# HGRN2 stage of a hybrid decoder layer on eight cores: where the chunk decay is applied, and the order of the work inside a head

## Chip, cores and metric

The kernel runs on all 8 cores of one Trainium2 chip. Each core has one prompt sequence of 2048 tokens and 16 of the 128 sample sequences of 4 tokens, 2112 token columns in all, and the whole set of weights. The metric is the device time in microseconds of the slowest core.

## What is computed

One layer: adaLN-modulated RMSNorm, a wide input projection, two parallel head groups (HGRN2 with 8 heads of 128x128 state, mLSTM with 4 heads of 256x256 state), then one output projection. The change is in the HGRN2 part:

```python
f = lb + (1.0 - lb) * sigmoid(hf); logf = log(f)
o_h, S_new = _hgrn2(hq, logf, hi, S_h, chunk)      # per head, k = 1 - f
y_h = _head_rms(o_h, hgrn_norm_g) * silu(hz)
# in one chunk, G = cumsum(logf) from the chunk's start:
A = einsum('bthk,btjhk,bjhk->bhtj', q, exp(G_t - G_j), k)   # t >= j
o = A @ v + (q * exp(G)) @ S
S_new = exp(G_L) * S + (k * exp(G_L - G)).T @ v
```

The kernel uses chunks of 128 tokens for the prompt (the recurrence is exact for any chunk) and one chunk of 4 tokens for each sample. With q~ = q exp(G) and k~ = k exp(-G), A is a plain product of q~ and k~, masked. The outputs are the new states, and the layer's output.

## The kernel before, in words

Every core runs four stages with a fence between them (`stage_end`): a prologue (norm, transposes, adaLN), the HGRN stage, the mLSTM stage with the output projection behind it. Each engine has its own hand-written program; semaphores join them, and every engine does its work in the order written.

The HGRN stage walks over NH = 40 units, five for each of 8 heads: four prompt units of 512 tokens (four chunks of 128) and one unit with the 64 sample tokens. `for n in range(NH + 2)` (L566 for TensorE, L702 ScalarE, L761 VectorE) is one slot per unit; below, slot 0 to 4 is u = n % 5. A slot holds, in TensorE's order:

- `t_work(n)`: gate projections (hf, hz) of units of the next head, two units in slot 0, one in slot 1, two in slot 2 (one of them the 64-column unit); L533;
- U of the unit before (L598): k-decayed^T v for its four chunks into the one PSUM bank bU; VectorE then forms the four states in S4 one after the other (L796, L799), ScalarE copies S4 to bf16 (L718) for the outputs;
- the unit's own projections hq (L533) and hi (L610), whose banks VectorE empties with q~ (L807) and v (L811);
- the sum of squares of unit n - 2 (L563), transposes of the decayed k into a bank (L619), VectorE's copy of it (L816);
- O of the unit before (L634, L637, samples L639, L641), then A of this unit (L649), which VectorE masks (L822, L824). ScalarE squares O (L730), VectorE multiplies it with the gate into mixT (L836).

The projections share a ring of four PSUM banks (bA to bD); use r waits until use r - 4 has been emptied (`h_bank_use`, `freed_by`, `pe_h_bank`).

The gate chain of a head: tanh and silu of hf and hz on ScalarE (L657, L660), logarithm (L667), cumulative sum by VectorE's scan (L743; units 0 and 1 in slot 2, units 2 to 4 at the end of slot 4 of the head before), exponentials exp(G), chunk decays eGL, exp(-G) (L674, L679, L681, L687) in two halves (tokens below and from 1024), and k~ by VectorE (L751). In slot 0 ScalarE's second-half exponentials stand ahead of the gates (`act_h`, L702 to L712). GpSimd makes kd = k~ exp(G_L) from it in two halves (`pool_h_kd`, L472, L476), which the transposes read.

The samples: their 16 old states of a head lie in Sin (1 MB). ScalarE copies them to bf16 (Sbb, L723) in slot 4, GpSimd spreads k over 16 masked copies (kexp, L511) and scales Sin by the decay (L513), TensorE makes the 16 products in four rounds of four through bU (`pe_h_round`, L551: round 0 and 1 in slot 0 of the next head, 2 and 3 in its slot 1), VectorE adds each round to Sin (L842). SP then stores Sin and loads the next head's (L431, L436).

The norm of a head's output: TensorE's sums of squares are copied and turned to a reciprocal root on ScalarE (L696, L690, L691), go to DRAM and come back broadcast over the partitions in five DMAs (L452), and GpSimd multiplies mixT by them in five pieces (L484).

## Time and profile before

| | us |
|---|---|
| median of 3 runs | 1125.03 |
| lowest, highest | 1121.63, 1177.17 |
| profiled execution, span of the slowest core | 1119.2 |
| spans of all 8 cores in it | 1105.9 to 1119.2 |
| busy in that span: PE, DVE, ACT, POOL | 880.0, 644.4, 472.9, 310.9 |

The profile is of one execution, on its slowest core (core 7). The span is from the first to the last instruction on that core; the page gives no other time for that execution. PE is TensorE, DVE VectorE, ACT ScalarE, POOL GpSimd, SP the queue that issues most DMAs. "<-" in brackets names what ended an engine's idle time. PEclk is the clock that TensorE was granted as a share of 2.4 GHz.

### The profile page before, as it was taken

The page shows a single profiled execution, that of the slowest core. Times are in us where ns is not written, and L with a number is a line of the kernel's source. Part 1 is how long each engine was busy: PE and PEld are TensorE (multiplying, and loading weights), DVE is VectorE, ACT ScalarE, POOL GpSimd, SP SyncE. Part 2 cuts the span into 40 slices and gives each one's busy share as a digit, 9 for nine tenths or more (in the row PEclk, how much of TensorE's full clock was granted, in tenths as well). Part 3 has the DMA queues.
Part 4 walks back from the last instruction along what each step waited for, and adds up shares of the span by engine and source line. Part 5 has one row for each costly group of instructions (what it writes and reads, how often), then busy time and mean ns, then how long its engine had stood idle before and what let it go on. Part 6 is the DMA issues. An engine that isn't in the chain of part 4 may idle for free.

```text
span 1119.2 us, 21175 instructions; the slowest of 8 cores (1105.9 to 1119.2 us)
## 1 busy us (share of the span) xinstructions
PE 880.0 (79%) x6698; PEld 496.3 (44%) x6698; DVE 644.4 (58%) x1294; ACT 472.9 (42%) x888; POOL 310.9 (28%) x440
## 2 busy tenths in 40 slices
PE   1277989586878686857499969986999699889997
PEld 1243646254445353535245535543455345434443
DVE  4264576656565656575136664675467546757555
ACT  3155445345353535342245544553455345522222
POOL 4132050505050505052413332322232323321000
PEclk9988889688989888978599999997999899989999
DMA  9971613231427142316412462353235345669543
GB/s 180 206 189 20 94 35 83 53 103 32 98 62 151 37 119 38 99 41 144 115 43 95 120 127 47 95 118 95 61 95 123 94 91 140 135 177 165 173 151 112
DMA packets 87320, 116.40 MB, mean 104 GB/s; under 512 B 7930, under 2 KB 67870, under 8 KB 86704
## 3 DMA queue, kind: packets, MB, share of 16 engines
q1 hardware_dynamic: 72624, 88.29, 28.2%
q0 software_dynamic: 13440, 26.24, 15.4%
q8 instruction: 61, 1.00, 0.4%
q10 hardware_dynamic: 1152, 0.52, 0.2%
q14 instruction: 43, 0.35, 0.1%
HBM read 105.46 MB, written 35.81 MB: 126 GB/s over the span
## 4 chain that ended last, share of the span: by engine, by line
PE 55%; DVE 12%; issue 11%; DMA 8%; ACT 8%; POOL 4%; POOLq 0%; DVEq 0%; SPq 0%; ACTq 0%
DVE arena L743 4%; DMA arena<-w_ada 4%; PE bC L1946 3%; PE bC L533 3%; PE bD L1946 3%; PE bD L533 3%; PE bA L1946 3%; PE bB L1946 2%; PE bB L533 2%; PE bA L1278 2%; PE bC L1278 2%; PE bD L1278 2%; PE bA L533 2%; DMA arena<-xp 2%; PE bUT L1392 2%
## 5 line engine op out<-in xcount | busy, mean ns | idle before, releaser
L472 POOL TENSOR_TENSOR mixT<-mixT,arena 128x1024 bf16<-128x1024 bf16 x16 | 37.4, 2339 | 237.2 <-DVE mixT L751 237.2
L1681 DVE SCALAR_TENSOR_TENSOR arena<-arena,gbc,bUT 128x514 f32<-128x514 f32 x60 | 44.9, 748 | 63.3 <-PE bUT L1371 63.3
L743 DVE TENSOR_TENSOR_SCAN arena<-msk,arena 128x512 f32<-128x512 f32 (+1 forms) x40 | 72.3, 1856 | 14.6 <-ACT arena L667 14.6
L1693 DVE SCALAR_TENSOR_TENSOR arena<-arena,gbc,bUT 128x512 f32<-128x512 f32 x64 | 47.5, 743 | 53.0 <-PE bUT L1392 52.8
L533 PE MATMUL bC<-hT,wbuf 128*128 128x512 bf16 (+1 forms) x224 | 57.1, 408 | 23.8 <-ACT arena L657 13.1
L1234 POOL TENSOR_TENSOR mixT<-arena 128x512 bf16<-128x512 f32 (+1 forms) x40 | 38.7, 988 | 82.4 <-DVE arena L1813 82.4
L1556 ACT ACTIVATE arena<-arena 128x256 bf16<-128x256 f32 x64 | 26.7, 417 | 82.2 <-DVE arena L1686 82.2
L484 POOL TENSOR_TENSOR mixT<-mixT,arena 128x512 bf16<-128x512 bf16 (+1 forms) x40 | 39.1, 996 | 74.0 <-DMA arena<-rsd 74.0
L730 ACT ACTIVATE arena<-bO 128x512 bf16<-128x512 f32 (+1 forms) x40 | 20.7, 517 | 90.5 <-PE bO L641 53.1
L533 PE MATMUL bA<-hT,wbuf 128*128 128x512 bf16 (+1 forms) x192 | 42.6, 369 | 12.0 <-ACT arena L657 9.6
L1204 POOL CAST arena<-arena 128x512 bf16<-128x512 f32 x64 | 39.1, 611 | 43.5 <-DMA arena<-sC 43.5
L799 DVE SCALAR_TENSOR_TENSOR arena<-arena,bUT 128x128 f32<-128x128 f32 x120 | 41.4, 345 | 15.5 <-PE bUT L598 5.0
L533 PE MATMUL bD<-hT,wbuf 128*128 128x512 bf16 (+1 forms) x184 | 45.6, 397 | 0.0
L551 PE MATMUL bUT<-arena 64*128 64x128 bf16 x128 | 15.5, 256 | 37.6 <-DVE arena L842 28.4
L533 PEld LDWEIGHTS bC<-hT,wbuf 128*128 128x128 bf16 x224 | 21.1, 111 | 51.4 <-issue 39.4
L1539 ACT ACTIVATE arena<-arena,gbc 128x514 bf16<-128x514 f32 x60 | 42.8, 714 | 0.0
L533 PE MATMUL bB<-hT,wbuf 128*128 128x512 bf16 (+1 forms) x200 | 42.7, 361 | 0.0
L1264 POOL TENSOR_TENSOR arena<-arena 128x4 f32<-128x4 f32 (+1 forms) x20 | 18.8, 940 | 83.1 <-DVE arena L1747 83.1
L718 ACT ACTIVATE arena<-arena 128x512 bf16<-128x512 f32 x32 | 20.1, 628 | 51.0 <-DVE arena L799 50.9
L842 DVE TENSOR_TENSOR arena<-arena,bUT 128x512 f32<-128x512 f32 x32 | 21.8, 682 | 30.1 <-PE bUT L551 25.9
L511 POOL TENSOR_TENSOR arena<-arena,rowmask_s 64x2048 bf16<-64x2048 bf16 x8 | 34.2, 4280 | 17.0 <-DVE arena L816 17.0
L1392 PE MATMUL bUT<-arena 64*128 64x256 bf16 x128 | 25.2, 277 | 16.6 <-DVE arena L1681 16.6
(484 smaller groups left out, 2275.7 us busy)
## 6 DMA issues: line engine op xcount, KB each, us to landing
arena<-sC SPq DMA_DIRECT2D x64, 256.0 KB, 2.8
oCs<-arena SPq DMA_DIRECT2D x64, 256.0 KB, 3.0
arena<-xp SPq DMA_DIRECT2D x16, 512.0 KB, 10.1
ohs<-arena SPq DMA_DIRECT2D x8, 1024.0 KB, 6.2
arena<-rsd SPq DMA_DIRECT2D x32, 256.0 KB, 3.4
wbuf<-xp SPq DMA_DIRECT2D x16, 512.0 KB, 4.7
wbuf<-w_h POOLq DMA_DIRECT2D x12, 512.0 KB, 7.7
wbuf<-w_mz POOLq DMA_DIRECT2D x4, 1024.0 KB, 10.3
```

Of the source, the lines that this page charges most:

```text
L484: e.tensor_tensor(out=v, in0=v, in1=rb2[m % 2][:, 0:T], op=ALU.mult)._wait_ge(s["ld_rb%d" % (m % 2)], 16 * (m // 2 + 1)).then_inc(s["mixn_g"])
L533: ins = e.matmul(bank[:, 0:T], lhsT=w[:, k, s_i, :], rhs=hT[:, k, tok0:tok0 + T], start=(k == 0), stop=(k == 7))
L743: e.tensor_tensor_scan(out=Gt[:, tok0:tok0 + T], data0=mk, data1=Gt[:, tok0:tok0 + T], initial=0.0, op0=ALU.mult, op1=ALU.add)._wait_ge(s[ ...
L799: e.scalar_tensor_tensor(out=S4[:, i, :], in0=S4[:, (i + 3) % 4, :], scalar=eGL[:, c:c + 1], in1=bU[:, i * 128:(i + 1) * 128], op0=ALU.mul ...
L1204: e.tensor_copy(out=Cgq2[r % 2][:, :, 0:256], in_=Cin[r % 3])._wait_ge(s["ld_C%d" % (r % 3)], 16 * (r // 3 + 1)).then_inc(s["cast_g"])
L1234: e.tensor_tensor(out=mixT[:, 8 + 2 * hm + kc, tok0:tok0 + T], in0=tt[kc], in1=smz[:, kc, :], op=ALU.mult)._wait_ge(s["t1_v"], 2 * x + kc ...
L1278: ins = e.matmul(bank[:, 0:T], lhsT=wmz[:, k, part, kc * 128:(kc + 1) * 128], rhs=hT[:, k, tok0:tok0 + T], start=(k == 0), stop=(k == 7))
L1392: ins = e.matmul(bUT[:, kc * 512:kc * 512 + 256], lhsT=kx2[r % 2][:, kc * 128:(kc + 1) * 128], rhs=vxs2[hm % 2][:, 0:256], start=True, sto ...
L1539: e.activation(out=Cgb2[c % 2], in_=Cst, func=AF.Copy, scale=gbc[:, 4 * (j - 1) + i, hm:hm + 1])._wait_ge(s["C_v"], c).then_inc(s["Cg_a"])
L1681: e.scalar_tensor_tensor(out=Cst, in0=Cst, scalar=gbc[:, 4 * (j - 1) + i, hm:hm + 1], in1=U, op0=ALU.mult, op1=ALU.add)._wait_ge(s["mU_p"] ...
L1693: e.scalar_tensor_tensor(out=Cin[r % 3], in0=Cin[r % 3], scalar=gbc[:, 16 + b, hm:hm + 1], in1=bUT.rearrange("p (a b) -> p a b", a=2)[:, : ...
L1946: ins = e.matmul(bank[0:rows, :], lhsT=mixT[:, k, i * 128:i * 128 + rows], rhs=wo(k, half), start=(k == 0), stop=(k == 15))
```

## The change

- `pool_h_kd` is gone: TensorE transposes k~ itself. U is then k~^T v, and S4 holds states before their decay. VectorE's update multiplies with the decay of the chunk before (`c = 4 * pu + i - 1`), and ScalarE's copy applies the chunk's own: four copies of 128x128 with a per-partition scale, and one more (Sout) for the stored state in slot 3's unit.
- kexp has 8 copies instead of 16: batches b and b + 8 share one, and a round's product takes only the 32 rows of its half.
- The sample states are scaled by GpSimd after all four rounds were added (`pool_h_Sdec`), in one operation at the start of the next head's GpSimd work; the store waits for it. Sbb gets a semaphore of its own and moves from slot 4 to slot 3.
- The four rounds stand in slot 0, one behind each projection there. VectorE's additions stand between the scans and the unit's own operations.
- The scans of units 2 to 4 move from slot 4 of the head before to slot 0. ScalarE does the gates ahead of the exponentials in slot 0; in slots 1 and 2 the state copy stands between tanh and silu; logarithm of the first half in slot 1, its exponentials and the second half's logarithm in slot 2.
- The gate work of unit 0 of a head moves from slot 0 to slot 4 of the head before that one, behind the transposes; the order of the bank ring follows.
- The broadcast is one DMA into a tile of 2112 columns (where kd was), and one multiplication.
- k~ of the next head's first half moves from slot 4 to slot 3. The last gate vector step of VectorE moves from slot 10 to slot 9 (`dve_g5`). SP loads the first mLSTM inputs in head 7's turn instead of head 6's. VectorE's mLSTM program waits for the squares' stores (st_rs) instead of the last multiplication.

```diff
-        kexp = AR.alloc(64, (16, 128), BF16)
+        kexp = AR.alloc(64, (8, 128), BF16); Sout = AR.alloc(128, (128,), F32)
+        rowm8 = AR.alloc(64, (8,), BF16)
...
-            return [] if h == 7 or u > 2 else [5 * h + 5 + x for x in ((0, 1), (2,), (3, 4))[u]]
+            if u == 4:
+                return [5 * h + 10] if h < 6 else []
+            if h == 7 or u == 3:
+                return []
+            return [5 * h + 5 + x for x in ((0, 1) if h == 0 else (1,), (2,), (3, 4))[u]]
...
-            h_bank_use += [(kind, m) for m in t_work(n) for kind in ("hf", "hz")] + [("hq", n), ("hi", n), ("kdT", n)]
+            gates_of_slot = [(kind, m) for m in t_work(n) for kind in ("hf", "hz")]
+            own = [("hq", n), ("hi", n), ("kdT", n)]
+            h_bank_use += own + gates_of_slot if n % 5 == 4 else gates_of_slot + own
...
-                e.wait_ge(s["Ss_v"], 4 * (h + 1))
+                if h == 7:
+                    sp_m_in(e)
+                e.wait_ge(s["Sdec_g"], h + 1)
                 e.dma_start(out=ohs[:, h].rearrange("b k v -> k b v"), in_=Sin).then_inc(s["st_ohs"], 16)
                 if h == 2:
                     sp_g_out(e)
                 if h < 7:
                     e.wait_ge(s["st_ohs"], 16 * (h + 1))
                     e.dma_start(out=Sin, in_=sh[:, h + 1].rearrange("b k v -> k b v")).then_inc(s["ld_Sin"], 16)
-                if h == 6:
-                    sp_m_in(e)
...
-            for j in range(5):
-                m = 5 * p + j
-                T = GROUPS[j][1]
-                if m >= 2:
-                    e.wait_ge(s["mixn_g"], m - 1)
-                e.dma_start(out=rb2[m % 2][:, 0:T], in_=rsd[p, j:j + 1, 0:T].partition_broadcast(128)).then_inc(s["ld_rb%d" % (m % 2)], 16)
+            if p:
+                e.wait_ge(s["mixn_g"], p)
+            e.dma_start(out=rbf, in_=rsd_flat[p:p + 1, 0:2112].partition_broadcast(128)).then_inc(s["ld_rb"], 16)
...
-        def pool_h_kd(e, h, half):
-
...
-            ins = e.tensor_tensor(out=v(kd), in0=v(kt), in1=eGL[:, 8 * half:8 * half + 8].unsqueeze(2).to_broadcast([128, 8, 128]),
-                                  op=ALU.mult)._wait_ge(s["eGL_a"], 2 * h + half + 1)
...
         def pool_h_mixn(e, h):
-            for j in range(5):
-                m = 5 * h + j
-                tok0, T = GROUPS[j]
-                v = mixT[:, h, tok0:tok0 + T]
-                e.tensor_tensor(out=v, in0=v, in1=rb2[m % 2][:, 0:T], op=ALU.mult)._wait_ge(s["ld_rb%d" % (m % 2)], 16 * (m // 2 + 1)).then_inc(s["mixn_g"])
+            v = mixT[:, h, :]
+            e.tensor_tensor(out=v, in0=v, in1=rbf, op=ALU.mult)._wait_ge(s["ld_rb"], 16 * (h + 1)).then_inc(s["mixn_g"])
...
+        def pool_h_kexp(e, h):
+
+            m = 5 * h + 4
+            e.wait_ge(s["kdt_v"], m + 1)
+            if h:
+                e.wait_ge(s["Us_p"], 4 * h)
+            e.tensor_tensor(out=kexp, in0=kdtok2[m % 2][0:64, 0, :].unsqueeze(1).to_broadcast([64, 8, 128]),
+                            in1=rowm8.unsqueeze(2).to_broadcast([64, 8, 128]), op=ALU.mult).then_inc(s["kx_g"])
+
+        def pool_h_Sdec(e, h):
+
+            e.wait_ge(s["Ss_v"], 4 * h + 4)
+            e.tensor_tensor(out=Sin, in0=Sin, in1=eGL2[h % 2][:, 16:32].unsqueeze(2).to_broadcast([128, 16, 128]),
+                            op=ALU.mult)._wait_ge(s["eGL_a"], 2 * h + 2).then_inc(s["Sdec_g"])
 
...
-            pool_h_kd(e, 0, 0)
-            pool_h_kd(e, 0, 1)
+            e.wait_ge(s["ld_rm"], 16)
+            e.tensor_tensor(out=rowm8, in0=rowmask[:, 0:8], in1=rowmask[:, 8:16], op=ALU.add).then_inc(s["rm8_g"])
+            e.wait_ge(s["rm8_g"], 1)
...
+                if h:
+                    pool_h_Sdec(e, h - 1)
                 if h >= 2:
                     pool_h_mixn(e, h - 2)
                 if h == 7:
                     pool_m_w(e)
-                if h < 7:
-                    pool_h_kd(e, h + 1, 0)
-                m = 5 * h + 4
-                e.wait_ge(s["kdt_v"], m + 1)
-                if h == 0:
-                    e.wait_ge(s["ld_rm"], 16)
-                if h:
-                    e.wait_ge(s["Us_p"], 4 * h)
-                e.tensor_tensor(out=kexp, in0=kdtok2[m % 2][0:64, 0, :].unsqueeze(1).to_broadcast([64, 16, 128]),
-                                in1=rowmask.unsqueeze(2).to_broadcast([64, 16, 128]), op=ALU.mult).then_inc(s["kx_g"])
-                e.tensor_tensor(out=Sin, in0=Sin, in1=eGL2[h % 2][:, 16:32].unsqueeze(2).to_broadcast([128, 16, 128]),
-                                op=ALU.mult)._wait_ge(s["Sb_a"], m + 1).then_inc(s["Sdec_g"])
-                if h < 7:
-                    pool_h_kd(e, h + 1, 1)
+                pool_h_kexp(e, h)
             e.wait_ge(s["ld_wbd"], 16)
+            pool_h_Sdec(e, 7)
             pool_h_mixn(e, 6)
...
-                ins = e.matmul(bU[:, (b % 4) * 128:(b % 4 + 1) * 128], lhsT=kexp[:, b, :], rhs=vtok2[m % 2][0:64, 0, :], start=True, stop=True)
+                rows = slice(32 * (b // 8), 32 * (b // 8) + 32)
+                ins = e.matmul(bU[:, (b % 4) * 128:(b % 4 + 1) * 128], lhsT=kexp[rows, b % 8, :], rhs=vtok2[m % 2][rows, 0, :], start=True, stop=True)
...
+            e.wait_ge(s["kt_v"], 2 * h + half_of(u))
+            for i in range(nch):
+                ins = e.transpose(out=bank[0:rows, i * 128:(i + 1) * 128], in_=kt2[h % 2][:, tok0 + i * 128:tok0 + i * 128 + rows], identity=identb)
...
+                if u:
+                    pe_h_U(e, n - 1)
+                if u == 0:
+                    if h == 0:
+                        for m in t_work(n):
+                            pe_h_one(e, "hf", m)
+                            pe_h_one(e, "hz", m)
+                        pe_h_hq(e, n)
+                        pe_h_hi(e, n)
+                    else:
+                        for m in t_work(n):
+                            pe_h_one(e, "hf", m)
+                        pe_h_round(e, h - 1, 0)
+                        for m in t_work(n):
+                            pe_h_one(e, "hz", m)
+                        pe_h_round(e, h - 1, 1)
+                        pe_h_hq(e, n)
+                        pe_h_round(e, h - 1, 2)
+                        pe_h_hi(e, n)
+                        pe_h_round(e, h - 1, 3)
+                elif u < 4:
...
+                        pe_h_one(e, "hf", m)
+                        pe_h_one(e, "hz", m)
+                    pe_h_hq(e, n)
+                    pe_h_hi(e, n)
+                else:
+                    pe_h_hq(e, n)
+                    pe_h_hi(e, n)
+                if n >= 2 and u != 4:
                     pe_h_ss(e, n - 2)
-                if n < NH:
-                    bank = pe_h_bank(e, "kdT", n).bitcast(BF16)
-                    e.wait_ge(s["kd_g"], 2 * h + half_of(u))
...
+                pe_h_kdT(e, n)
+                if u == 4:
+                    for m in t_work(n):
+                        pe_h_one(e, "hf", m)
+                        pe_h_one(e, "hz", m)
+                    pe_h_ss(e, n - 2)
+                if n:
+                    pe_h_O(e, n - 1)
+                pe_h_A(e, n)
+            pe_h_round(e, 7, 0)
+            pe_h_ss(e, NH - 2)
+            pe_h_O(e, NH - 1)
+            for rnd in range(1, 4):
+                pe_h_round(e, 7, rnd)
+            pe_h_ss(e, NH - 1)
...
-                e.wait_ge(s["kt_v"], 2 * h)
-                e.wait_ge(s["eGL_a"], 2 * h)
+                e.wait_ge(s["kt_v"], 2 * h - 1 + half)
+                e.wait_ge(s["eGL_a"], 2 * h - 1 + half)
...
+            for i in range(4):
+                c = 4 * pu + i
+                ins = e.activation(out=Sb2[p % 2][:, i, :], in_=S4[:, i, :], func=AF.Copy,
+                                   scale=eGL[:, c:c + 1])._wait_ge(s["S_v"], 4 * prompts_before(p) + i + 1)
+            if pu == 3:
+                if ph:
+                    e.wait_ge(s["st_ohp"], 16 * ph)
+                ins = e.activation(out=Sout, in_=S4[:, 3, :], func=AF.Copy, scale=eGL[:, 15:16])
+            ins.then_inc(s["Sb_a"])
+            if pu == 3:
+                e.wait_ge(s["Sb_a"], prompts_before(p) + 1)
...
+                if u == 0:
+                    for m in work:
+                        act_h_gates(e, m)
                     act_h_exp(e, h, 1)
                     act_h_expn(e, h, 1)
...
+                    if n:
+                        act_h_sq(e, p)
+                if u == 1:
+                    for m in work:
+                        act_h_tanh(e, m)
+                    act_h_Sb(e, p)
+                    for m in work:
+                        act_h_silu(e, m)
+                    if h < 7:
+                        act_h_ln(e, h + 1, 0)
+                    act_h_sq(e, p)
+                    if h:
+                        act_h_ssS(e, h - 1)
+                if u == 2:
+                    for m in work[:1]:
+                        act_h_tanh(e, m)
...
+                    act_h_Sb(e, p)
+                    for m in work[:1]:
+                        act_h_silu(e, m)
+                    for m in work[1:]:
                         act_h_gates(e, m)
...
+                    if h < 7:
+                        act_h_exp(e, h + 1, 0)
+                        act_h_expn(e, h + 1, 0)
+                        act_h_ln(e, h + 1, 1)
+                    act_h_sq(e, p)
+                if u == 3:
+                    act_h_Sb(e, p)
+                    if h:
+                        act_h_rstd(e, h - 1)
+                    act_h_Sbb(e, h)
+                    act_h_sq(e, p)
+                if u == 4:
+                    act_h_Sb(e, p)
+                    for m in work:
+                        act_h_gates(e, m)
+                    act_h_sq(e, p)
+            act_h_sq(e, NH - 1)
+            act_h_ssS(e, 7)
             act_h_rstd(e, 7)
...
-            for j in range(2, 5):
-                dve_h_scan(e, 0, j)
...
+                if u:
+                    dve_h_S(e, n - 1)
+                if n >= 2:
                     dve_h_mix(e, n - 2)
-                if n >= 6 and u == 1:
-                    for rnd in range(1, 4):
-                        dve_h_states(e, h - 1, rnd)
-                if n < NH and u == 0:
+                if n == 9:
+                    dve_g5(e)
+                if u == 0:
+                    dve_h_scan(e, h, 2)
+                    if h:
+                        dve_h_states(e, h - 1, 0)
+                    dve_h_scan(e, h, 3)
+                    dve_h_scan(e, h, 4)
+                    if h:
+                        dve_h_states(e, h - 1, 1)
+                if u == 1:
                     dve_h_kt(e, h, 1)
-                if n < NH and u == 2 and h < 7:
+                if u == 2 and h < 7:
                     dve_h_scan(e, h + 1, 0)
                     dve_h_scan(e, h + 1, 1)
...
+                if u == 3 and h < 7:
+                    dve_h_kt(e, h + 1, 0)
+                dve_h_qt(e, n)
+                if u == 0 and h:
+                    dve_h_states(e, h - 1, 2)
+                dve_h_vtok(e, n)
+                if u == 0 and h:
+                    dve_h_states(e, h - 1, 3)
+                dve_h_kdt(e, n)
+                dve_h_At(e, n)
+            dve_h_mix(e, NH - 2)
+            dve_h_states(e, 7, 0)
+            dve_h_mix(e, NH - 1)
+            for rnd in range(1, 4):
+                dve_h_states(e, 7, rnd)
...
+                else:
+                    c = 4 * pu + i - 1
+                    e.scalar_tensor_tensor(out=S4[:, i, :], in0=S4[:, (i + 3) % 4, :], scalar=eGL[:, c:c + 1], in1=bU[:, i * 128:(i + 1) * 128],
+                                           op0=ALU.mult, op1=ALU.add).then_inc(s["S_v"])
...
         def dve_h_states(e, h, rnd):
-            e.wait_ge(s["Sdec_g"], h + 1)
+            e.wait_ge(s["Sbb_a"], h + 1)
...
-                    e.wait_ge(s["mixn_g"], 40)
+                    e.wait_ge(s["st_rs"], 256)
```

The functions `pe_h_one`, `pe_h_U`, `pe_h_hq`, `pe_h_hi`, `pe_h_kdT`, `pe_h_O`, `pe_h_A`, `act_h_tanh`, `act_h_silu`, `act_h_sq`, `act_h_Sbb`, `dve_h_qt`, `dve_h_vtok`, `dve_h_kdt` and `dve_h_At` hold the bodies that stood in the loops.

## Rows read from the trace of the kernel before

**Rows 1.** The page's first line.
```profile
span 1119.2 us, 21175 instructions; the slowest of 8 cores (1105.9 to 1119.2 us)
```

**Rows 2.** Windows: stretch, length, busy PE, PEld, DVE, ACT, POOL; PEclk, DMA share, GB/s.
```profile
144.60:199.30 54.70, 47.03 (x484) 29.22 (x483) 38.52 (x70) 25.86 (x36) 14.29 (x7) 0.88 0.25 60
199.30:259.80 60.50, 43.47 (x385) 26.07 (x385) 37.99 (x61) 26.60 (x41) 18.77 (x12) 0.83 0.30 72
426.80:482.90 56.10, 42.10 (x376) 25.16 (x377) 33.93 (x52) 26.01 (x37) 18.21 (x11) 0.91 0.28 69
482.90:527.50 44.60, 30.70 (x295) 21.23 (x295) 31.39 (x50) 10.55 (x18) 19.10 (x13) 0.77 0.50 114
527.50:548.40 20.90, 3.67 (x35) 2.19 (x35) 3.94 (x8) 5.15 (x8) 11.66 (x7) 0.50 0.34 104
560.00:700.00 140.00, 123.42 (x835) 67.25 (x833) 76.57 (x201) 66.29 (x149) 37.58 (x80) 0.98 0.36 87
```

**Rows 3.** PE timeline in head 4: start, length, engine, line, operation, tiles, shape, count.
```profile
305.86 0.38 PE L598 MATMUL bUT<-arena 128*128 128x128 bf16 x4 [0.31 <-DVE arena L816]
306.08 1.89 PE L533 MATMUL bA<-hT,mixT 128*128 128x512 bf16 x8
307.81 1.95 PE L610 MATMUL bB<-mixT,hT 128*128 128x128 bf16 x32
...
311.17 0.38 PE L598 MATMUL bUT<-arena 128*128 128x128 bf16 x4 [0.31 <-DVE arena L816]
```

**Rows 4.** PE timeline: the waits at the seams of heads 0, 2 and 5.
```profile
104.27 3.40 PE L533 MATMUL bC<-hT,wbuf 128*128 128x512 bf16 x8 [5.67 <-ACT arena L657]
...
209.22 3.57 PE L533 MATMUL bC<-hT,wbuf 128*128 128x512 bf16 x8 [9.88 <-DVE mixT L967]
...
329.13 3.51 PE L533 MATMUL bC<-hT,wbuf 128*128 128x512 bf16 x8 [4.98 <-ACT arena L657]
```

**Rows 5.** ACT timeline: exponentials, squares, copies, table load; the last sample-state copy.
```profile
324.35 1.11 ACT L674 ACTIVATE arena<-arena 128x1088 f32<-128x1088 f32 x1 [6.34 <-DVE arena L743]
...
337.82 0.22 ACT L730 ACTIVATE arena<-bO 128x64 bf16<-128x64 f32 x1 [7.11 <-PE bO L641]
...
347.71 0.63 ACT L718 ACTIVATE arena<-arena 128x512 bf16<-128x512 f32 x1 [1.42 <-DVE arena L799]
...
350.48 0.59 ACT L696 ACTIVATE arena<-bUT 128x512 f32<-128x512 f32 x1
351.09 1.28 ACT L667 ACT_TABLE_LOAD   x1
...
527.03 1.91 ACT L723 ACTIVATE arena<-arena 128x2048 bf16<-128x2048 f32 x1 [0.60 <-DMA arena<-sh]
```

**Rows 6.** DVE timeline: scans beside GpSimd work, and alone.
```profile
316.78 7.53 DVE L743 TENSOR_TENSOR_SCAN arena<-msk,arena 128x512 f32<-128x512 f32 x3
...
353.66 2.34 DVE L743 TENSOR_TENSOR_SCAN arena<-msk,arena 128x512 f32<-128x512 f32 x2 [2.04 <-ACT arena L667]
```

**Rows 7.** POOL timeline: expansion of k, state scaling, two norm multiplications.
```profile
149.96 3.59 POOL L511 TENSOR_TENSOR arena<-arena,rowmask_s 64x2048 bf16<-64x2048 bf16 x1
153.53 3.64 POOL L513 TENSOR_TENSOR arena<-arena 128x2048 f32<-128x2048 f32 x1
...
332.83 2.32 POOL L484 TENSOR_TENSOR mixT<-mixT,arena 128x512 bf16<-128x512 bf16 x2
```

**Rows 8.** DVE timeline in the same stretch as the first of rows 7.
```profile
150.29 3.41 DVE L934 TENSOR_TENSOR mixT<-mixT 128x68 f32<-128x68 f32 x1
...
154.29 4.03 DVE L751 SCALAR_TENSOR_TENSOR mixT<-arena 128x1088 bf16<-128x1088 f32 x1
```

**Rows 9.** SP timeline: store and load of the sample states; the last load.
```profile
349.15 0.39 SPq L431 DMA_DIRECT2D ohs<-arena  x1
355.85 0.73 SPq L436 DMA_DIRECT2D arena<-sh  x1
...
511.60 0.72 SPq L436 DMA_DIRECT2D arena<-sh  x1
```

344 lines of the change are left out of this document (155 added, 189 removed).

## The prediction

> **What bounds the kernel now.** I read the table of windows first, cut at the end of each head's last slot. Heads 3 to 6 of the HGRN stage fill 259.8 to 482.9 us, 223.1 us in all or 55.8 each [rows 2]. In the head shown VectorE is busy 33.9 us of 56.1, ScalarE 26.0, GpSimd 18.2; TensorE shows 42.1, part of it at the lower clock (mean grant 0.91). No engine is full, so the stage is bound by the order of waits. The PE timeline says what TensorE needs: a prompt slot without gate work (slot 3) takes 5.31 us from one state update to the next (305.86 to 311.17), of which 0.31 is a wait, so 5.0 us is work; an eight-matmul projection takes 1.73 us (306.08 to 307.81) [rows 3]. A head is four such slots (20.0), eight more projections for the gates of a later head (13.8), and the 64-column unit with the four state rounds, about 3: 36.8 us at the 2.4 GHz level. The other 19 us are waits and their after-effect.
>
> Where they sit: at the head's seam. VectorE runs the second-half scans (three calls, 7.53 us) at the end of slot 4; on its own it needs 2.34 us for two [rows 6]. ScalarE has waited 6.34 us for them before it starts the exponentials at 324.35, then a table load, and only then the gates whose banks TensorE needs: 4.98 us of idle TensorE, after which eight matmuls take 3.51 us instead of 1.89, the 1.2 GHz level after that idle time [rows 3 to 5]. The same is seen at 104.27 (5.67 idle) and, with the gate vectors queued behind the scans, at 209.22 (9.88 idle) [rows 4]. Then come the rounds, each waiting for VectorE to empty the one bank bU.
>
> Why the scans are long: during GpSimd's expansion of k at 149.96 (3.59 us) a VectorE operation on 128x68 elements takes 3.41 us and ends just behind it; during the state scaling at 153.53 (3.64) the k~ product started at 154.29 lasts 4.03 and ends 1.15 after it [rows 7, 8]. These VectorE operations, whose inputs both lie in SBUF, and GpSimd's take turns by whole instructions; the 128x68 one got its turn between two GpSimd instructions that stood back to back.
>
> **The change, part by part.**
>
> *kd removed.* GpSimd loses two multiplications per head, for which the transposes had to wait, and TensorE transposes k~ itself. The decay goes into the scalar of VectorE's update (count and shape unchanged) and into ScalarE's state copies. Those were one 128x512 copy of 0.63 us; now four of 128x128, one more for the output in slot 3. The trace has no 128x128 copy: bounds are the 128x64 activation at 0.22 and the 128x512 at 0.63 each [rows 5]. I take 0.28, nearest the smaller, so four are 1.1 us; they start as each chunk of the state is ready and are done about 0.4 us after the fourth. Hidden either way unless ScalarE itself is late. Ends per head: +1 and +8 us of ScalarE work; I take +2.
>
> *kexp halved.* Eight copies instead of sixteen: 3.59 us alone becomes 1.8 [rows 7]. Started at slot 4's k copy, it lies behind the new gate unit and ends before round 0, except in the last two heads, which have no gates there (some 2 us of wait each).
>
> *Sample states scaled last.* The 3.6 us scaling moves behind the rounds, so rounds no longer wait for it, but the store does. The round trip: rounds done at +9.7 us after the seam, scaling to +13.3, store 6.7 us (349.15 to 355.85 [rows 9]), load about 7.5 (bounds 6.7 as the store, and 15.5: the last load, issued at 511.60, let the copy start only at 527.1 [rows 5, 9]). That is +27.5; the copy for the sample unit is due behind the state copy in slot 3 at about +32. It fits by 4.5 us. At head 3 the gate-vector stores share the queue; I allow 3 us once.
>
> *Broadcast in one piece.* Five DMAs and five multiplications become one each; the multiplication is 2.32 us for 1024 columns [rows 7], so 4.8 for 2112. Nobody in the stage waits for it, but it holds the turn against VectorE for 4.8 us.
>
> *Scans moved to slot 0, gates ahead of the exponentials, one gate unit moved to slot 4.* In slot 0 GpSimd has nothing to run, so the scans take 1.2, 1.2 and 0.3 us. TensorE's seam wait goes, and with it the low clock. The exponentials now end near +8 us, the k~ product falls in slot 1 at +12.4, beside the moved scaling, one turn later: +14.7. The first bank that waits for it is the transpose's at +17.4, so 2 us of slack. ScalarE switches tables six times per head instead of four, 1.28 us each [rows 5]: +2.6, giving about 31 us of 40. VectorE keeps 29 (33.9 less the 4.9 by which the scans are stretched).
>
> *Rounds in slot 0.* With a projection (1.73) between two rounds, VectorE's addition (0.7) is covered; before, two of three were bare.
>
> The slots: slot 0 is 5.0 + 3.5 (gates) + 1.4 (four rounds) = 10.0; slot 1 is 8.6; slot 2, with the 64-column unit, 9.1; slot 3 is 5.3 plus the k~ product's 1.2 less 0.5 of VectorE's slack there, 6.0; slot 4 is 5.6, mostly its gates. Sum 39.3. Slots that have no wait left on any of three engines are rare, so I add 0.35 per slot, from the 0.31 wait that the good slots now show [rows 3]: 41 per steady head.
>
> The Trainium skill (ScalarE: Activation LUTs, section What ACT_TABLE_LOAD costs) puts 1.28 us for the load and 1.38 for a drain on each switch. Here the row shows 350.48 + 0.59 followed at 351.09 by a load of 1.28, with no drain seen [rows 5]; with the page's drain on each of six switches ScalarE would have about 8 us more to do per head; as an estimate from that page the time would be rival A's or some 20 us above it.
>
> The sum, against the profiled span of 1119.2 [rows 1]: head 0 loses its 5.67 wait and the slow projections behind it, -8. Head 1, 54.7 to 45 (41 plus 4 of gate setup), -9.7. Head 2, 60.5 to 43.5 (its 9.88 wait goes, 2.5 of transposes stay), -17. Heads 3 to 6, 223.1 to 44 + 41 + 41 + 38.5 = 164.5 (head 6 has no gates in slot 4), -58.6. Head 7, 44.6 to 34 (it has the rounds but no gates), -10.6. Tail, 20.9 to 20, since the scaling now stands between the rounds and the last multiplication, -1. Together -104.9: span 1014.3. The median of the runs, 1125.0, is 5.8 above that span (launch and the ends); with it 1020.
>
> **The rivals.**
>
> *A: ScalarE becomes the bound.* Slots 1 and 2 hold 15.5 us of its work in 17.7: three switches, two rounds of copies, gates, two long exponentials, two logarithms. For: it is in order and the squares stand last. If each switch there costs double or a copy 0.63, it ends slot 2 some 4 us later and the next state copy delays TensorE by 3.5 per head. Seven heads, 25 us: 1045.
>
> *B: GpSimd's turn.* If the 4.8 us multiplication follows the scaling before the waiting k~ product gets in, the product is 5 to 6 us late, past its 2 us of slack: 3.5 us per head, or where it also hits the first-half scans, 7: 1045 to 1070. Against: the back-to-back pair in rows 7 and 8 let VectorE in. The Trainium skill (SBUF — State Buffer, section Who interferes with whom) calls it an exclusive lock held for the whole instruction by whichever starts first; the stretched rows 7 and 8 agree with that.
>
> *C: state round trip.* If the load takes 15.5 us in every head, as once above, and the store too, because weights and the large broadcast share the DMA engines, the copy in slot 3 can start at 13.3 + 31 = +44 instead of +32 and blocks the squares behind it: 11 to 12 us per head, six heads: 1085 to 1092.
>
> *D: the seam wait only moves* (the change doesn't do what it says). The scans are now later against the gates; if tanh of slot 1 waits for the k~ product beyond its slack, the same idle time returns in slot 1 with the low clock, and only the kd work and the rounds are won, 4 to 5 us per head: 1090 or just under 2% off.
>
> *E, slower: the clock.* If TensorE, kept busy without pauses, were granted the 1.2 GHz level, a head's 36.8 us of work becomes 73.6 against 55.8: seven heads cost 125 us, 1245. It decides once the mean grant in the stage falls under 36.8 / 55.8 = 0.66. Against: from 560 to 700 us TensorE is busy 88% with a grant of 0.98 [rows 2].
>
> **How the numbers follow.** Forecast 0.72 (its own spread 1000 to 1040: 0.5 us per slot either way is 20 us), A 0.10, B 0.08, C 0.05 (a quarter of it within 2%), D 0.03 (half within 2%), E 0.02. The time is the forecast's, 1020. The range 1000 to 1058 takes in A and the near half of B, the copy's price between its ends, and leaves C, D and E out. Two per cent, about what a measurement of this kernel can tell from no change, is 22 us: faster 0.94, same 0.04, slower 0.02.
>
> **What would show it.** Right: heads 3 to 5 about 41 us apart; no PE wait above 2 us at the seam; projections of 1.89 us throughout, grant above 0.95; scans 1.2 us; copies near 0.28; 48 or so table loads in the stage; the sample copy not waiting for its DMA outside head 3. Wrong: squares issued late behind ScalarE's exponentials (A), the k~ product stretched beyond 4 us (B), the sample copy released by a DMA (C), TensorE waiting for the tanh of slot 1 (D), a grant below 0.7 (E). A head of 46 us or more means that my slot walk missed a wait.

## The result and the profile after

The changed kernel takes 1036.3 us (median of 4 runs) and the kernel before 1124.7, measured together: ratio 0.923, 95% interval 0.920 to 0.926. The forecast was 1020, its range 1000 to 1058. So the time lies in the range and 16 us above the point. One execution of the kernel before, 1177.2 us, was in a slower state of the chip and is left out of the ratio.

The profiled execution has a span of 1040.4 us; core 1 is the slowest, and all rows of after below are of core 1. First the page: busy time per engine, to be set beside the table of the kernel before, and the granted clock in 40 slices.

```profile
PE 858.5 (83%) x6698; PEld 490.2 (47%) x6698; DVE 607.8 (58%) x1294; ACT 517.3 (50%) x1006; POOL 251.7 (24%) x385
...
PEclk9998999999999998859998899988998899899999
```

Then the windows from one head's last A product (the 128x64 matmul of slot 4) to the next, as in [rows 2]: length, busy time of PE, PEld, DVE, ACT and POOL, granted clock, DMA share, GB/s. Head 1 to head 7 stand first, and then the tail to the end of the HGRN stage.

```profile
137.84:188.89 51.05, 44.71 (x486) 28.69 (x484) 33.79 (x77) 32.41 (x53) 7.44 (x6) 0.93 0.34 86
188.89:234.57 45.68, 40.83 (x386) 25.57 (x384) 33.14 (x54) 31.89 (x56) 9.88 (x4) 0.96 0.32 80
234.57:276.08 41.51, 38.51 (x378) 23.92 (x376) 28.70 (x52) 31.71 (x52) 11.81 (x6) 1.00 0.47 113
276.08:317.67 41.59, 38.34 (x377) 23.89 (x376) 28.58 (x52) 31.70 (x52) 12.32 (x7) 1.00 0.58 125
317.67:359.17 41.50, 38.40 (x377) 23.93 (x375) 28.63 (x52) 31.71 (x52) 11.79 (x6) 1.00 0.46 104
359.17:399.42 40.25, 35.31 (x362) 22.73 (x360) 28.57 (x52) 29.47 (x49) 9.64 (x4) 0.98 0.36 89
399.42:441.74 42.32, 27.06 (x296) 18.72 (x295) 25.07 (x49) 14.90 (x30) 12.34 (x6) 0.78 0.50 114
441.74:459.60 17.86, 3.94 (x37) 2.33 (x37) 4.21 (x8) 2.69 (x5) 8.76 (x5) 0.50 0.38 113
```

Heads 3 to 5 take 41.5 us against 55.8 before, and the grant in them is 1.00. Head 7 stands out: as long as the others, with PE busy for 27.1 of 42.3 us. The saving lies in this stage alone. Its end, read as the first transpose of the convolution's old rows (line 1524, line 1401 before), has a median over the eight cores of 459.45 us against 546.25, which is 86.8 less. From there to the last instruction the median core takes 569.9 against 565.2; in the twelve experiments below the same stretch is 566.0 to 569.9 with no pattern by edit, so I give it no cause. Versions that do the same work up to head 0's key expansion start it at 133.3 to 135.9 us (medians of 1, 12 and the changed kernel), so a difference of 2 to 3 us in a stage end says nothing. Below, "stage end" is this median, and a "steady head" is the mean of the four intervals between the starts of GpSimd's key expansion in heads 2 to 6, again the median over the cores: 41.6 us after, 55.8 before.

The seam of a steady head, on TensorE. In these timelines a row is start, duration, engine, line, operation, and in brackets the idle time before it and what ended it.

```profile
276.08 0.22 PE L641 MATMUL bS<-arena,mixT 128*64 128x64 bf16 x1
276.23 1.90 PE L527 MATMUL bA<-hT,wbuf 128*128 128x512 bf16 x8
278.06 0.39 PE L546 MATMUL bUT<-arena 32*128 32x128 bf16 x4
278.38 1.90 PE L527 MATMUL bB<-hT,wbuf 128*128 128x512 bf16 x8
280.22 0.39 PE L546 MATMUL bUT<-arena 32*128 32x128 bf16 x4
```

No row has a bracket. Where [rows 3, 4] had 4.98 us of idle time and projections of 3.51 us, there is no wait, projections take 1.90, and the rounds (L546) are covered. VectorE in the same stretch needs 1.22 and 1.40 us (two calls, one of them of 64 columns) for its three scans, where [rows 6] had 7.53. GpSimd's halved expansion (273.97, 1.89 us) has ended before they start, and its next long operation starts 5 us behind them, as its rows show.

```profile
277.58 1.22 DVE L839 TENSOR_TENSOR_SCAN arena<-msk,arena 128x512 f32<-128x512 f32 x1
...
279.29 1.40 DVE L839 TENSOR_TENSOR_SCAN arena<-msk,arena 128x512 f32<-128x512 f32 x2
...
289.36 1.52 DVE L846 SCALAR_TENSOR_TENSOR mixT<-arena 128x1088 bf16<-128x1088 f32 x1
```
```profile
286.13 3.60 POOL L486 TENSOR_TENSOR arena<-arena 128x2048 f32<-128x2048 f32 x1 [8.66 <-DVE arena L963]
289.70 5.25 POOL L472 TENSOR_TENSOR mixT<-mixT 128x2112 bf16<-128x2112 bf16 x1
```

ScalarE waits 4.57 us for VectorE's key product (L846) in slot 1, copies the state in four pieces and loads a table for silu alone:

```profile
290.98 0.69 ACT L708 ACTIVATE arena<-bB,arena 128x512 f32<-128x512 f32 x1 [4.57 <-DVE mixT L846]
291.56 1.27 ACT L760 ACTIVATE arena<-arena 128x128 bf16<-128x128 f32 x4
292.85 1.28 ACT L714 ACT_TABLE_LOAD   x1
```

Head 7's hole, on ScalarE, TensorE, GpSimd's and SP's queues. The sample copy (L773) waits for its load, issued at 420.12; GpSimd issued two loads of mLSTM weights (1 MB and 0.5 MB) at 419.78 and 420.37.

```profile
436.80 1.91 ACT L773 ACTIVATE arena<-arena 128x2048 bf16<-128x2048 f32 x1 [9.67 <-DMA arena<-sh]
```
```profile
439.34 0.59 PE L558 MATMUL bUT<-arena 128*128 128x512 bf16 x1 [9.56 <-ACT arena L779]
```
```profile
419.78 0.59 POOL L1270 DMA_DIRECT2D wbuf<-w_mz  x1
420.37 0.54 POOL L1272 DMA_DIRECT2D wbuf<-w_mo  x1
```
```profile
420.12 0.72 SPq L447 DMA_DIRECT2D arena<-sh  x1
```

### The profile page after: what moved, and what is told of

Read it like the earlier page. It is cut to its first block, busy times and chain, and to the rows that moved or that the text cites. A ratio compares the mean times of both kernels' runs of the same rounds, so it can differ in the third digit from the quotient of the medians.

```text
span 1040.4 us, 21152 instructions; the slowest of 8 cores (1018.8 to 1040.4 us)
## 1 busy us (share of the span) xinstructions
PE 858.5 (83%) x6698; PEld 490.2 (47%) x6698; DVE 607.8 (58%) x1294; ACT 517.3 (50%) x1006; POOL 251.7 (24%) x385
## 4 chain that ended last, share of the span: by engine, by line
PE 58%; DVE 11%; issue 11%; DMA 8%; ACT 7%; POOL 4%; POOLq 1%; another core or an unknown queue 0%; DVEq 0%; ACTq 0%; SPq 0%
DMA arena<-w_ada 4%; PE bC L2069 3%; PE bA L1401 3%; PE bD L2069 3%; PE bC L527 3%; PE bC L1401 3%; PE bA L2069 3%; PE bB L2069 3%; PE bD L1401 2%; PE bB L527 2%; PE bA L527 2%; PE bD L527 2%; PE bB L1401 2%; PE bUT L1515 2%; PE bA L1437 2%
## 5 line engine op out<-in xcount | busy, mean ns | idle before, releaser
L480 POOL TENSOR_TENSOR arena<-arena 64x1024 bf16<-64x1024 bf16 x8 | 15.1, 1885 | 201.0 <-DVE arena L941 201.0
L913 DVE SCALAR_TENSOR_TENSOR arena<-arena,bUT 128x128 f32<-128x128 f32 x120 | 41.6, 347 | 18.7 <-PE bUT L577 8.2
L1327 POOL CAST arena<-arena 128x512 bf16<-128x512 f32 x64 | 39.1, 611 | 51.3 <-DMA arena<-sC 51.2
L760 ACT ACTIVATE arena<-arena 128x128 bf16<-128x128 f32 x128 | 44.6, 396 | 12.3 <-DVE arena L913 9.4
L527 PE MATMUL bC<-hT,wbuf 128*128 128x512 bf16 (+1 forms) x216 | 46.2, 360 | 3.0 <-DVE mixT L1093 2.1
L486 POOL TENSOR_TENSOR arena<-arena 128x2048 f32<-128x2048 f32 x8 | 28.8, 3604 | 76.0 <-DVE arena L963 76.0
L527 PE MATMUL bA<-hT,wbuf 128*128 128x512 bf16 (+1 forms) x200 | 42.2, 356 | 5.2 <-DVE hT L265 3.3
L839 DVE TENSOR_TENSOR_SCAN arena<-msk,arena 128x512 f32<-128x512 f32 (+1 forms) x40 | 39.5, 1022 | 4.0 <-ACT arena L721 4.0
L472 POOL TENSOR_TENSOR mixT<-mixT 128x2112 bf16<-128x2112 bf16 x8 | 38.9, 4864 | 9.5 <-DMA mixT<-rsd 9.5
L527 PE MATMUL bD<-hT,wbuf 128*128 128x512 bf16 (+1 forms) x184 | 39.1, 355 | 0.1
L527 PE MATMUL bB<-hT,wbuf 128*128 128x512 bf16 (+1 forms) x200 | 38.3, 335 | 0.5 <-DVE arena L922 0.5
L1401 PE MATMUL bA<-hT,wbuf 128*128 128x512 bf16 (+1 forms) x160 | 38.1, 389 | 0.8 <-DVE arena L1875 0.8
L188 ACT ACTIVATE arena<-arena 128x1024 bf16<-128x1024 f32 (+1 forms) x17 | 18.0, 1057 | 40.1 <-DMA arena<-xp 39.8
L1401 PE MATMUL bD<-hT,wbuf 128*128 128x512 bf16 (+1 forms) x160 | 37.0, 380 | 0.7 <-DMA wbuf<-w_mz 0.6
L1401 PE MATMUL bC<-hT,wbuf 128*128 128x512 bf16 (+1 forms) x152 | 35.1, 379 | 1.7 <-DMA wbuf<-w_mz 1.6
```

The lines of the kernel that those rows point to most:

```text
L472: e.tensor_tensor(out=v, in0=v, in1=rbf, op=ALU.mult)._wait_ge(s["ld_rb"], 16 * (h + 1)).then_inc(s["mixn_g"])
L527: ins = e.matmul(bank[:, 0:T], lhsT=w[:, k, s_i, :], rhs=hT[:, k, tok0:tok0 + T], start=(k == 0), stop=(k == 7))
L760: ins = e.activation(out=Sb2[p % 2][:, i, :], in_=S4[:, i, :], func=AF.Copy, scale=eGL[:, c:c + 1])._wait_ge(s["S_v"], 4 * prompts_before( ...
L839: e.tensor_tensor_scan(out=Gt[:, tok0:tok0 + T], data0=mk, data1=Gt[:, tok0:tok0 + T], initial=0.0, op0=ALU.mult, op1=ALU.add)._wait_ge(s[ ...
L913: e.scalar_tensor_tensor(out=S4[:, i, :], in0=S4[:, (i + 3) % 4, :], scalar=eGL[:, c:c + 1], in1=bU[:, i * 128:(i + 1) * 128], op0=ALU.mul ...
L1327: e.tensor_copy(out=Cgq2[r % 2][:, :, 0:256], in_=Cin[r % 3])._wait_ge(s["ld_C%d" % (r % 3)], 16 * (r // 3 + 1)).then_inc(s["cast_g"])
```

## The experiments

Each ratio is to the kernel before, measured together with it; the changed kernel's is 0.923 (0.920 to 0.926).

**1. The weight loads behind head 7's key expansion.**
```diff
-                if h == 7:
-                    pool_m_w(e)
                 pool_h_kexp(e, h)
+                if h == 7:
+                    pool_m_w(e)
```


> The changed kernel, in which GpSimd issues the loads of the mLSTM weights (1 MB and 0.5 MB, issued at 419.78 and 420.37 us of the changed kernel's trace) behind the key exponentials of head 7, not ahead of them. Theory: the sample state of head 7 (issued at 420.12) came late because these weights moved on the same DMA engines, so the 9.67 us that the sample copy waited in head 7 (and PE's 9.56 us behind it) go, and head 7 takes 33 to 34 us for 42.3: 8 to 9.5 us less than the changed kernel, ratio 0.990 to 0.993. Rival: the sample state is late for a reason of its own (its own 4-byte rows, the issue), and the wait stays at 8 to 10 us: 0 to 2 us less.

Ratio 0.916 (0.912 to 0.919); stage end 449.3, 10.2 us less; head 7 takes 33.3. ScalarE's copy in this run has no wait:
```profile
423.19 1.89 ACT L773 ACTIVATE arena<-arena 128x2048 bf16<-128x2048 f32 x1
```
The theory holds. The same 1 MB load, issued at 416.37, was there when ScalarE came to it 6.8 us later; beside the weights it took 16.7 us (420.12 to 436.8). Of the 10.2 us, 7.9 are in head 7 (41.2 to 33.3 between expansions); 1.8 lie ahead of head 0's expansion, which the edit doesn't touch.

**2. Exponentials ahead of the gates in slot 0, in the changed kernel.**
```diff
                 if u == 0:
+                    act_h_exp(e, h, 1)
+                    act_h_expn(e, h, 1)
                     for m in work:
                         act_h_gates(e, m)
-                    act_h_exp(e, h, 1)
-                    act_h_expn(e, h, 1)
```


> The changed kernel with the exponentials of the second half ahead of the gates in slot 0 on ScalarE, as before the change; everything else of the change stays. Theory: what released the tensor engine at the seam is the gates' place, so the gate product's bank comes free two exponentials and two table loads later (about 5 us) and the tensor engine waits 2 to 3 us more per head and falls to the lower clock behind it: 12 to 20 us more than the changed kernel. Rival: moving the second-half scans off the end of slot 4 alone had cured the seam, and the order costs less than 3 us in all.

Ratio 0.923 (0.917 to 0.929), stage end 458.9: no difference, so the theory falls. But two effects cancel. A steady head is 0.9 us shorter (40.7): the gates' tanh and silu of slots 0 and 1 follow one another without exponentials between, and the table load for silu behind the 4.57 us wait is gone. Head 0 is longer: its expansion starts at 139 to 142 us for 133 to 137. It has no earlier head's work to cover the gates, and ScalarE then waits 9.54 us where it waited 3.59:
```profile
113.75 0.69 ACT L708 ACTIVATE arena<-bB,arena 128x512 f32<-128x512 f32 x1 [9.54 <-DVE mixT L846]
```

**3. Gates ahead of the exponentials in the kernel before, nothing else.** The diff is that of 2, reversed, in the kernel before.

> The kernel before, with one edit of the change alone: the gates ahead of the second-half exponentials on ScalarE in slot 0. Theory: the seam wait of the tensor engine (4.98 us, with the low clock behind it about 8 us for each of heads 1 to 7 in the steady state) ends at the gates, so the time falls by 25 to 50 us. Rival: the seam is held by several things (scans at the end of slot 4, the decayed key copy) and the wait only takes another name: 5 to 15 us less.

Ratio 0.990 (0.985 to 0.994), 11 us less; a steady head takes 51.3, 4.5 less, while heads 1 and 2 are 2.7 and 2.9 us longer. The rival's number holds, and so does what it says: the wait takes another name. The waits of VectorE and TensorE (core 7):
```profile
316.24 7.54 DVE L743 TENSOR_TENSOR_SCAN arena<-msk,arena 128x512 f32<-128x512 f32 x3
...
328.16 1.29 DVE L751 SCALAR_TENSOR_TENSOR mixT<-arena 128x1088 bf16<-128x1088 f32 x1 [3.75 <-ACT arena L687]
```
```profile
331.79 0.58 PE L551 MATMUL bUT<-arena 64*128 64x128 bf16 x4 [4.03 <-DVE arena L842]
```
The scans still take 7.54 us, so the exponentials and the key product behind them are late, VectorE's round addition stands behind that product, and TensorE waits for it.

**4. Only the decay moved into the state copies and the prompt's decayed key copy removed, in the kernel before.** The main lines:
```diff
-            ins = e.tensor_tensor(out=v(kd), in0=v(kt), in1=eGL[:, 8 * half:8 * half + 8].unsqueeze(2).to_broadcast([128, 8, 128]),
-                                  op=ALU.mult)._wait_ge(s["eGL_a"], 2 * h + half + 1)
...
-                    e.activation(out=Sb2[p % 2], in_=S4, func=AF.Copy)._wait_ge(s["S_v"], 4 * prompts_before(p) + 4).then_inc(s["Sb_a"])
+                    eGL = eGL2[ph % 2]
+                    for i in range(4):
+                        c = 4 * pu + i
+                        ins = e.activation(out=Sb2[p % 2][:, i, :], in_=S4[:, i, :], func=AF.Copy,
+                                           scale=eGL[:, c:c + 1])._wait_ge(s["S_v"], 4 * prompts_before(p) + i + 1)
...
```


> The kernel before, with one part of the change alone: the chunk decay put in by ScalarE's state copies (four of 128 columns for one of 512), the prompt's decayed key copy on GpSimd left out, the 64 sample columns of it kept; scans, gates, rounds and the sample scaling stand as before. Theory: the seam, not GpSimd, bounded the kernel before, so this part alone is worth little: 8 us less to 8 us more. Rival: GpSimd's long products held VectorE and the transposes up, and removing them is the main gain: 20 us less or more than that.

Ratio 1.010 (1.006 to 1.014), 11 us more; a steady head takes 57.1. That is 3 us beyond the theory's end, and far from the rival. GpSimd and VectorE (core 7) say why:
```profile
318.40 3.60 POOL L509 TENSOR_TENSOR arena<-arena,rowmask_s 64x2048 bf16<-64x2048 bf16 x1 [26.85 <-DVE arena L826]
321.96 3.60 POOL L511 TENSOR_TENSOR arena<-arena 128x2048 f32<-128x2048 f32 x1
```
```profile
319.88 6.77 DVE L763 SCALAR_TENSOR_TENSOR mixT<-arena 128x1024 bf16<-128x1024 f32 x1
326.57 2.51 DVE L755 TENSOR_TENSOR_SCAN arena<-msk,arena 128x512 f32<-128x512 f32 x3
```
Without the key copy ahead of them, GpSimd's expansion and scaling start sooner and meet the key product, which takes 6.77 us for 1.22; the scans behind it are short. Together 9.28 us, before 8.75 (1.22 and 7.53). So the stretch only moved. The rest of the 1.3 us per head may be the four copies for one; no run parts them.

**5. The scans back at the end of slot 4, in the changed kernel.**
```diff
                 if u == 0:
-                    dve_h_scan(e, h, 2)
...
+                if u == 4 and h < 7:
+                    for j in range(2, 5):
+                        dve_h_scan(e, h + 1, j)
```
Head 0 keeps its scans in slot 0.

> The changed kernel with the scans of the second half back at the end of slot 4 (one head ahead, behind the causal copy), the gates still ahead of the exponentials. The run with the exponentials first showed that the order alone is worth nothing in the changed kernel (40.6 us for a steady head against 41.5). Theory now: the place of the scans is what opened the seam; at the end of slot 4 they stand between VectorE's slot 4 and its sample work of slot 0, so a steady head takes 3 to 5 us more: 20 to 35 us more than the changed kernel. Rival: the two are a pair, and either of them alone opens the seam (the gates are first here): 0 to 8 us more.

Ratio 0.924 (0.918 to 0.930), stage end 462.2, steady head 41.7. The theory falls: the place of the scans is worth 0.1 us a head. The three scans take 2.50 us in slot 4 too, so they are short in either place.

**6. Scans in slot 4 and exponentials first.** Both diffs, 2 and 5.

> The changed kernel with the scans of the second half back in slot 4 and the exponentials ahead of the gates in slot 0: the seam's order as it was before, with the rest of the change in place (decay in the copies, rounds in one slot, sample scaled last, second half of the keys in slot 1). Theory (the pair: either edit alone opens the seam): 5 us or more per steady head come back, some 40 us more than the changed kernel and over 30 more than with the scans alone put back. Rival (the place of the scans alone decides): the same as with the scans alone put back, within 5 us. Second rival (neither decides, the gain comes from the rounds and the sample work): within 8 us of the changed kernel.

Ratio 0.922 (0.918 to 0.925), stage end 463.6, steady head 40.8. The pair falls as well; the second rival stands.

**7. State rounds 2 and 3 back in slot 1.**
```diff
+                if u == 1 and h:
+                    pe_h_round(e, h - 1, 2)
+                    for m in t_work(n):
+                        pe_h_one(e, "hf", m)
+                    pe_h_round(e, h - 1, 3)
+                    for m in t_work(n):
+                        pe_h_one(e, "hz", m)
...
-                        pe_h_round(e, h - 1, 2)
                         pe_h_hi(e, n)
-                        pe_h_round(e, h - 1, 3)
...
```


> The changed kernel with state rounds 2 and 3 back in slot 1, ahead of the prompt's update products, as before the change; the sample scaling that waits for the last of them comes a slot later. Theory: the rounds in slot 1 hold VectorE and the tensor engine in turn where the scans and the key products stand, 2 to 3 us per head: 12 to 20 us more than the changed kernel. Rival: the rounds only move and the tensor engine has other work in both slots: 0 to 4 us more.

Ratio 0.933 (0.928 to 0.938), stage end 473.9: 14.4 us more, a steady head 44.3, the number that the theory has. TensorE and ScalarE in slot 1:
```profile
298.24 0.38 PE L605 MATMUL bB<-identb,mixT 128*128 128x128 bf16 x4 [1.06 <-ACT arena L713]
299.29 0.27 PE L621 MATMUL bO<-arena 128*128 128x128 bf16 x2 [0.67 <-ACT arena L765]
...
301.29 3.37 PE L527 MATMUL bC<-hT,wbuf 128*128 128x512 bf16 x8 [0.91 <-ACT mixT L719]
```
```profile
297.30 0.69 ACT L713 ACTIVATE arena<-bB,arena 128x512 f32<-128x512 f32 x1 [8.19 <-DVE mixT L851]
```
The rows show three waits of 0.7 to 1.1 us and a projection at the 1.2 GHz level: 2.6 us idle and 1.5 from the clock against 2.7 measured, part of it made up elsewhere. All three waits are for ScalarE (tanh, state copy, silu), which itself waits 8.19 us for the key product, 4.57 in the changed kernel: on VectorE that product stands behind the two additions and the state update. A projection stands between the two rounds here too, and no round has a wait.

**8. The edits of 1 and 2 together.**

> The changed kernel with both edits that came out at or below it: the mLSTM weight loads behind head 7's key exponentials, and the exponentials ahead of the gates in slot 0. Theory: they add up, 10.2 us from the load (measured at the end of the HGRN stage) and 0.9 for each of five steady heads and a little in head 1: 14 to 16 us less than the changed kernel at the end of the HGRN stage, ratio to it 0.985 to 0.988. Rival: with the exponentials first head 7 meets its own stall (the run with them first ended its HGRN stage only 0.6 us ahead of the changed kernel though its heads were 0.9 shorter): 8 to 11 us less.

Ratio 0.917 (0.913 to 0.921), stage end 451.9, 7.6 us less than the changed kernel: close to the rival's number, not by its cause; the theory's sum of 14 to 16 falls. Head 7 is 32.8 us, with no stall; head 0's expansion starts at 142 to 144 us, 7 later.

**9. The gate unit back in slot 0, in the changed kernel.**
```diff
-            if u == 4:
-                return [5 * h + 10] if h < 6 else []
...
-            return [5 * h + 5 + x for x in ((0, 1) if h == 0 else (1,), (2,), (3, 4))[u]]
+            return [5 * h + 5 + x for x in ((0, 1), (2,), (3, 4))[u]]
...
```
The unit's two projections stand at the start of slot 0, ahead of the first round.

> The changed kernel with the gate unit that had moved to slot 4 back in slot 0 (four gate projections there, none in slot 4). The scans and the order of gates and exponentials have shown no effect, alone or together (steady heads 40.7 to 41.6), so one more part of what I called the seam is left. Theory: it is this unit; with four gate projections in a row TensorE fills all four banks while ScalarE still holds them, and slot 4 has nothing that covers the masked copies of k: 3 to 5 us more per steady head, 20 to 35 us more than the changed kernel. Rival: no part of the seam's order matters as long as the gates come first, and the gain lies in the decayed key copy and the sample work: 0 to 8 us more.

Ratio 0.937 (0.933 to 0.941), stage end 475.5, steady head 44.3: 16 us more, between the two. TensorE at the end of slot 4:
```profile
329.38 0.22 PE L619 MATMUL bO<-arena 128*128 128x128 bf16 x1 [1.68 <-ACT arena L766]
...
330.06 3.44 PE L525 MATMUL bD<-hT,wbuf 128*128 128x512 bf16 x8
```
No bank is waited for in these rows. What is lost is the cover in slot 4: the output product waits 1.68 us for ScalarE's state copies, and the next projection runs at the 1.2 GHz level (3.44 for 1.89): 3.2 us, where a head is 2.7 longer. L766 is the fifth copy, the output's Sout; it carries the semaphore, though the product doesn't read it.

**10. All three parts of the seam undone** (diffs 2, 5 and 9).

> The changed kernel with all three parts of the seam undone: the gate unit in slot 0, the scans of the second half at the end of slot 4, the exponentials ahead of the gates. The rest stands (no decayed key copy, decay in the copies, rounds in one slot, second half of the keys in slot 1, sample scaled last). Theory: these three are the seam wait of before (4.98 us, then projections at 3.51 for 1.89), and only together: 6 to 8 us more per steady head, 45 to 60 us more than the changed kernel. Rival: the seam wait came from VectorE's and GpSimd's stretched scans, which are short now wherever they stand; then the three cost what the gate unit alone costs, within 5 us.

Ratio 0.935 (0.931 to 0.939), stage end 476.7, steady head 43.8. The theory falls, the rival holds: the three cost what the gate unit alone costs (475.5). VectorE and ScalarE (core 1), with seam, scans and exponentials in the order of before; here the scans take 2.79 us, in the other steady heads of this core 3.8:
```profile
287.09 2.79 DVE L840 TENSOR_TENSOR_SCAN arena<-msk,arena 128x512 f32<-128x512 f32 x3
```
```profile
289.91 1.11 ACT L729 ACTIVATE arena<-arena 128x1088 f32<-128x1088 f32 x1 [2.56 <-DVE arena L840]
```

**11. The same, with GpSimd kept busy at the seam.** Two products on a region of their own; they add to the work and to nothing of the result. The region is set to zero once, in head 0.
```diff
                 pool_h_kexp(e, h)
+                if h < 7:
+                    for i in range(2):
+                        e.tensor_tensor(out=extra, in0=extra, in1=extra, op=ALU.mult)
```


> The kernel with all three parts of the seam undone, and GpSimd given back some of the time that it had at the seam before: behind the key expansion of each of heads 0 to 6 two products of 128x2048 bf16 elements on a region that nothing else uses (some 3.6 us each; they compute nothing of the result). With the seam undone and no such work the three scans took 2.8 to 3.8 us there, ScalarE waited 2.6 to 3.5 us for them, TensorE's wait at the gate projections was under 2 us, and a steady head took 44.2 us. Theory: it was GpSimd's time beside VectorE's scans that made the seam wait of before, not the seam's order; the scans take 7 to 9 us again, ScalarE waits 6 us or more, TensorE waits 3 to 5 us for a gate bank and falls to the lower clock behind it, and a steady head takes 49 to 52 us: 35 to 55 us more than without the two products. Rival: the stretched scans are covered, as the tensor engine has the rounds to do in slot 0, and the gain over before lies in the rounds and in what the transposes no longer wait for: under 12 us more.

Ratio 0.981 (0.978 to 0.984), some 50 us more than 10; stage end 524.0, 47 more; steady head 52.0. GpSimd, VectorE, ScalarE and TensorE (core 1):
```profile
301.64 8.07 POOL L512 TENSOR_TENSOR arena<-arena 128x2048 bf16<-128x2048 bf16 x2
```
```profile
300.26 10.71 DVE L845 TENSOR_TENSOR_SCAN arena<-msk,arena 128x512 f32<-128x512 f32 x3
```
```profile
311.00 1.11 ACT L734 ACTIVATE arena<-arena 128x1088 f32<-128x1088 f32 x1 [10.44 <-DVE arena L845]
```
```profile
312.35 0.58 PE L549 MATMUL bUT<-arena 32*128 32x128 bf16 x4 [4.82 <-DVE arena L974]
...
315.77 3.29 PE L530 MATMUL bC<-hT,wbuf 128*128 128x512 bf16 x8 [2.84 <-ACT arena L714]
```
The theory holds, with scans longer than its 7 to 9 us: with the expansion, GpSimd's rows now add up to 9.96 us at the seam, where those of the kernel before had 7.13 (key copy and expansion, shown below). The scans take 7.1 us more than in 10 (10.6 for 3.5, mean of four steady heads), a head 8.2 us more: nothing covers them. GpSimd gives nothing to the chain here; it only takes turns from VectorE.

**12. The weight loads late, the exponentials first in heads 1 to 7 only.**
```diff
+                    if h:
+                        act_h_exp(e, h, 1)
+                        act_h_expn(e, h, 1)
                     for m in work:
                         act_h_gates(e, m)
+                    if h == 0:
+                        act_h_exp(e, h, 1)
+                        act_h_expn(e, h, 1)
```


> The changed kernel with the mLSTM weight loads behind head 7's key exponentials, and the exponentials ahead of the gates in slot 0 of heads 1 to 7, not of head 0 (where they had cost 8 to 10 us: head 0's mark at 142 to 144 us for 132 to 138). Theory: 10.2 us from the load and 5 to 6 from the five or six heads that are 0.9 shorter: the HGRN stage ends 15 to 16 us ahead of the changed kernel, ratio to it 0.985. Rival: head 0 was late for another reason than this order, and the stage ends where it did with both edits everywhere, 8 us ahead.

1023.0 us, ratio 0.908 (0.905 to 0.911), stage end 445.9, 13.6 us less than the changed kernel: 1.5 short of the theory's 15 to 16 and far from the rival's 8. Head 0's expansion starts at 132.5 to 136.8 us again. This version beats both kernels; its interval and that of the changed kernel don't overlap.

## Why the prediction was right and where it was wrong

**The total.** -104.9 was forecast for the stage, -88.8 came between the two profiled cores (548.4 to 459.6; -86.8 by the medians). The 16 us of the miss are in three terms. *Head 7*: 34 forecast, 42.3 measured; by the start of the expansions 41.2, and 33.3 once the weight loads move. The failing number is the load, put at 7.5 us in every head, its upper bound (15.5) used only for rival C. I had read the 15.5 from [rows 5, 9] without asking what shared the DMA engines in head 7: GpSimd issues the weight loads in its turn of that head. In the kernel before they were issued at 509.04 and 509.63, just ahead of the load with the 15.5, and in the changed kernel they met it again. C's mechanism was right there, in one head of eight. *Head 1*: 45 forecast, 51.05 measured. TensorE has six waits in it of up to 2.1 us, 6.1 in all, three of them, with 4.6 us, at the gate vectors' work, and one is followed by a 3.17 us projection (grant 0.93); "4 of gate setup" was a guess without a row, and it was 6 short. *Head 2*: 45.7 for 43.5. There rival B's turn did occur once: the key product started at 202.78, just behind GpSimd's 4.21 us multiplication (202.52), and took 5.09 us. Heads 3 to 6 came at 41.5, 41.6, 41.5 and 40.25 against 44, 41, 41 and 38.5. That this sum is right to 0.4 us is in part luck: the 3 us allowed in head 3 never came, and made up for the 1.75 missing in head 6. The tail was 17.9 for 20, and head 0 ended at 137.8 us, forecast at 136.6. The 5.8 us added for "launch and the ends" are 1.6 here (1041.95 us for the execution with the span of 1040.4); the rest was spread between executions.

**The seam.** The step "Scans moved to slot 0, gates ahead of the exponentials, one gate unit moved to slot 4 ... TensorE's seam wait goes" gave one effect to three edits. The effect is real (no bracket at the seam), but in the changed kernel the first two have no share in it. The place of the scans is worth 0.1 us a head (5), the order of gates and exponentials costs 0.9 in the steady heads and saves some 6 in head 0 (2), the gate unit is worth 2.7, as the rows read as cover for slot 4, not through its bank (9). While the scans are long, gates first do help: in the kernel before this order alone gives 4.5 us a steady head (3).

What opened the seam was half named in the same text, in "Why the scans are long", and then credited to the move: GpSimd's long operations no longer run beside the scans. GpSimd in a steady head of the kernel before (core 7):
```profile
317.07 2.62 POOL L472 TENSOR_TENSOR mixT<-mixT,arena 128x1024 bf16<-128x1024 bf16 x1 [23.75 <-DVE mixT L751]
319.65 4.51 POOL L511 TENSOR_TENSOR arena<-arena,rowmask_s 64x2048 bf16<-64x2048 bf16 x1
324.13 3.60 POOL L513 TENSOR_TENSOR arena<-arena 128x2048 f32<-128x2048 f32 x1
```
The three scans of [rows 6] end at 324.3, so it is the key copy and the expansion that lie beside them, and the scaling comes just behind. They took 1.22, 2.85 and 3.63 us, the last of them on 64 columns, which takes 0.26 alone. With the copy gone, the expansion halved and the scaling in slot 1 the scans are short in slot 4 too (5). Taking away the copy alone isn't enough, as the other two then slide forward (4). With the scans short, undoing the whole seam costs no more than the gate unit (10); with the scans stretched by hand to 10.7 us, the head takes 52.0 (11). The Trainium skill (SBUF — State Buffer, section Who interferes with whom) has a VectorE instruction with two SBUF inputs contend with a GpSimd instruction that reads SBUF, and calls this an exclusive lock; experiments 4 and 11 agree, the first with a product of 6.77 us beside operations of 3.60, the second with 10.71.

**The rounds.** "With a projection between two rounds, VectorE's addition is covered" holds by the timeline: in the steady heads no round (L546) has a bracket. At head 7's seam, which has no gate unit ahead, round 0 waits 1.51 us for the key expansion, as forecast ("some 2 us"). The 2.7 us a head of experiment 7 are another effect, which the prediction doesn't have: two rounds in slot 1 put the key product off, and ScalarE and then TensorE wait for it.

**kd removed.** Alone it costs 0.6 to 1.4 per cent (4). "Hidden either way unless ScalarE itself is late" was wrong of the copies: one 128x128 copy takes 0.40 us (mean of 128; as neighbours overlap, 44.6 us of busy time in all), not 0.28, and TensorE waits up to 1.7 us for them in slot 4 wherever no gate unit stands ahead (9). In the changed kernel one does, but for the last two heads: in head 6 the wait is 2.0.

**What makes up the 86.8.** Undone one at a time, the gate unit is 16 and the rounds are 14. For GpSimd's turn an estimate: before, key product and scans took 8.75 us for some 4.0, 4.7 more, and experiment 11 shows a little over 1 us of head per us of stretch, so some 5 a head, 35 in all. It is an estimate, as no run takes the stretch alone out of the kernel before, and it supposes that the parts add up. Some 20 us are left, for the transposes that no longer wait for the key copy, the rounds that no longer wait for the scaling, and what the parts do together. That share wasn't taken apart further and stays open.

**The rivals.** A fell: ScalarE is busy 31.7 us of 41.5 and waits 4.57 in slot 1, and no drain is seen at its table loads: the activation at 290.98 and the copies behind it end at 292.83, and the load starts at 292.85. D fell in the changed kernel: the tanh of slot 1 does wait 4.57 us for the key product, but TensorE waits at most 0.7 us for it in the steady heads. Experiment 7 shows D's mechanism, with the product some 3 us later, and in experiment 3 the wait moved too, to the rounds. B came once, in head 2, and C in head 7 alone. E fell: the grant is 1.00 in heads 3 to 5. The forecast's own spread, 1000 to 1040, held the time, near its upper end. All parts were changed together, so the total tests their sum only: parts with no effect of their own (scans, order) and a cause that was only half named (GpSimd's turn) gave the right time.

## What to carry to other kernels

When several edits remove one wait, ask which of them would have removed it alone; here the one that mattered (where GpSimd's long operations fall) was not the one that stood at the wait. Look for GpSimd operations that lie beside VectorE's chain, and move or shorten them before the order is touched; removing one may only let the next slide into the gap. And a load that is on time in every iteration but the last has to be checked against what the next stage prefetches; the first iteration, without earlier work as cover, may want another order than the rest.

## What the runs showed of the hardware

- A VectorE scan of 128x512 takes 1.2 us alone. In experiment 11 the two long ones took 6.06 and 4.55 us (the third, of 64 columns, 0.26). The first, from 300.26, ends 1.1 us behind GpSimd's first product (301.64, 3.59 us), the second 1.1 us behind the second product (305.31, 4.40 us): each pays for the rest of what GpSimd runs. A busy time that grows on VectorE, as here, is then a wait for GpSimd and no work.
- Where GpSimd has two instructions back to back, a waiting VectorE instruction may get its turn between them or not. The second scan of the kernel before (317.92, 2.85 us) got it, between the copy and the expansion; the key product of experiment 4 (319.88, 6.77 us) and the first scan of experiment 11 did not, and waited for both.
- A ScalarE activation on 128x128 with a scale per partition takes 0.396 us, over half of a 128x512 one (0.63 [rows 5]); four cost 1.27 us where they stand together, 1.76 where each waits for its chunk.
- A wait as short as 1.7 us on TensorE was followed by a projection at the 1.2 GHz level (3.44 us for 1.89, experiment 9), and so were three of 1.06, 0.67 and 0.91 us within 5 us (3.37, experiment 7). The first cost nearly twice its length.
- One load of 1 MB that takes at most 6.8 us alone took 16.7 with 1.5 MB of weights issued within 0.4 us of it.
